# A two-layer hybrid transformer step: products, gates and the last expert's tail in another order

### What does this kernel compute?

```python
for l in range(DEPTH):                      # two layers, 256 tokens, width 1024, float32
    proj = h @ w_in[l]
    u, hq, hf, hi, hg, cq, ckv, kidx, widx, gates = jnp.split(proj, split_at, axis=-1)
    y_ssm = s5_branch(u, ...)
    y_hg = hgrn2_branch(hq, hf, hi, hg, ...)
    y_att = dsa_branch(cq, ckv, kidx, widx, ...)      # top 64 keys of an index score, softmax
    g = sigmoid(gates).reshape(bsz, seq, 3, D_MODEL)
    mixed = g[:, :, 0] * y_ssm + g[:, :, 1] * y_hg + g[:, :, 2] * y_att
    h = layer_norm(ALPHA * h + mixed @ w_o[l], ln_g[l, 0], ln_b[l, 0])
    ffn = swiglu(h, ...) if l == 0 else moe_ffn(h, router, wg, wu, wd)   # layer 2: 8 experts, top 2
    h = layer_norm(ALPHA * h + ffn, ln_g[l, 1], ln_b[l, 1])
```

### What does the change do?

Gates 0, 1, 3, 4 and 5 of layer 2 are divided into high and low parts, the low part by GpSimd. The glu product `ys` is made by VectorE instead of GpSimd, and the branch products stand in another order. The `w_o` product finishes one token block before it begins the next. The router's chain has fewer operations, and the first evacuations and splits around it change places. At the turn between experts one split (`g`, 0, 1) goes behind `y_h` and `y_l`. The last group's transpose goes into the down product before it. In the last expert the last down products and the scattering go by column half. The last layer norm is reordered, and VectorE loads the overflow count ahead of the expert loop.

```diff
@@ divided()
+            early = tuple((("gate", l, c), "lq" if c == 4 else "pT") for c in (0, 1, 3, 4, 5)) if l > 0 else ()
...
-                (("wout", l, 2, 0), "lq"), (("wout", l, 2, 1), "qT"), (("wout", l, 0), "pT"),
+                (("wout", l, 2, 0), "lq"), (("wout", l, 2, 1), "kv"), (("wout", l, 0), "qT"),
@@ GpSimd
+            def low_by_pool(*name):
+
+                n, (m, home) = job_at[name], div_at[name]
+                pool.wait_ge(S("high_made"), m + 1)
+                pool.tensor_tensor(low[n % RAW], raw[n % RAW], high[home].bitcast(F32), ALU.subtract
+                                   ).then_inc(S("low_by_pool"), 1)
...
+                else:
+                    for c in (0, 1, 3, 4, 5):
+                        low_by_pool("gate", l, c)
...
-                taken(pool, "glu", l)
-                pool.wait_ge(S("gelu"), L)
-                pool.tensor_tensor(ys, yg, ysig, ALU.mult).then_inc(S("ssm_out"), 1)
...
+                    pool.wait_ge(S("sel"), 1)
                     for tb in range(TB):
                         pool.wait_ge(S("ht_l"), tb + 1)
                         pool.tensor_scalar(h_t[:, tb, :], h_t[:, tb, :], ALPHA, 0.0, ALU.mult, ALU.add
@@ ScalarE, expert()
                     else:
-                        hi_e(x, "d", g, 0), hi_e(x, "d", g, 1)
+                        hi_e(x, "d", g, 0)
                         evac_e(x, et_h[g % 2], "t", g, src=by(P), frees=False)
+                        hi_e(x, "d", g, 1)
                 if not x.last:
                     gathered(x)
-                    hi_e(x, "g", 0, 0, ahead=1), hi_e(x, "g", 0, 1, ahead=1)
+                    hi_e(x, "g", 0, 0, ahead=1)
                 act.wait_ge(S("gslot"), x.it + 1)
                 for i in range(2):
                     act.activation(y_h[:, 512 * i:512 * i + 512], x.full(act, "y", i)[:, :], ACT.Copy,
                                    scale=gslot[:, 0:1]).then_inc(S("y_h"), 1)
                 if not x.last:
-                    hi_e(x, "u", 0, 0, ahead=1)
+                    hi_e(x, "g", 0, 1, ahead=1), hi_e(x, "u", 0, 0, ahead=1)
@@ TensorE
-                y_attention(0), y_attention(1)
+                y_attention(0), y_attention(1), y_attention(2)
                 pe.wait_ge(S("ys_low"), L)
-                y_ssm(0), y_attention(2), y_ssm(1), y_attention(3), y_ssm(2), y_ssm(3)
+                y_ssm(0), y_attention(3), y_ssm(1), y_ssm(2), y_ssm(3)
 
                 for pr in range(2):
-                    for kh in range(2):
-                        w = parts(("wo", l, 2 * pr + kh), 4)
-                        for tb in range(TB):
-                            b = bank_for("wo", l, 2 * pr + tb) if kh == 0 else bank[plan[("wo", l, 2 * pr + tb)][0]]
+                    for tb in range(TB):
+                        b = bank_for("wo", l, 2 * pr + tb)
+                        for kh in range(2):
+                            w = parts(("wo", l, 2 * pr + kh), 4)
@@ TensorE, down_e()
+                by_column = x.last and g == GR_MOE - 1
...
+                for m in range(4):
+                    half, i = (m % 2, m // 2) if by_column else (m // 2, m % 2)
...
+                    if g == GR_MOE - 2 and (half, i) == (0, 1):
+                        turned_e(x, g + 1)
...
-                x.taken(pe, "y", 0), x.taken(pe, "y", 1)
-                for q in range(4):
+                x.taken(pe, "y", 0)
+                if not x.last:
+                    x.taken(pe, "y", 1)
+                for q in scatter_order(x):
@@ VectorE, mixer
-                dve.wait_ge(S("ys_high"), L)
-                dve.tensor_tensor(ys_l, ys, ys_h.bitcast(F32), ALU.subtract).then_inc(S("ys_low"), 1)
+                dve.wait_ge(S("gelu"), L)
+                taken(dve, "glu", l)
+                dve.tensor_tensor(ys, yg, ysig, ALU.mult).then_inc(S("ssm_out"), 1)
...
-                two_branches(0), two_branches(1), all_branches(0)
-                two_branches(2), mixed_rest(0), all_branches(1)
-                two_branches(3), mixed_rest(1), all_branches(2)
+                two_branches(0)
+                dve.wait_ge(S("ys_high"), L)
+                dve.tensor_tensor(ys_l, ys, ys_h.bitcast(F32), ALU.subtract).then_inc(S("ys_low"), 1)
+                two_branches(1)
                 low_part("wo", l, 1)
-                mixed_rest(2), all_branches(3)
+                two_branches(2), all_branches(0)
+                two_branches(3), mixed_rest(0)
+                all_branches(1), all_branches(2), mixed_rest(1)
+                all_branches(3), mixed_rest(2)
+                low_part("wo", l, 2)
                 mixed_rest(3)
-                low_part("wo", l, 2)
@@ VectorE, router
-                link(dve.tensor_tensor(tmp, src, wide(rs[:, m, :], (P, TB, NE)), ALU.is_equal))
-                link(dve.tensor_tensor(tmp, tmp, r8b, ALU.mult))
+                dve.scalar_tensor_tensor(tmp[:, 0, :], src[:, 0, :], rs[:, m, 0:1], r8, ALU.is_equal, ALU.mult)
+                link(dve.scalar_tensor_tensor(tmp[:, 1, :], src[:, 1, :], rs[:, m, 1:2], r8, ALU.is_equal, ALU.mult))
...
-            link(dve.tensor_scalar(rank, b[:, 0:TB * NE].rearrange("p (b e) -> p b e", e=NE), 1.0, None, ALU.add))
-            link(dve.tensor_reduce(cur[:, 3:4], b[:, 2 * NE:3 * NE], AX_X, ALU.max))
-            link(dve.tensor_tensor(rank, rank, msk, ALU.mult))
-            link(dve.tensor_scalar(rank, rank, -1.0, None, ALU.add))
-            dve.tensor_copy(over_i, cur[0:1, 3:4]).then_inc(S("over_ready"), 1)
-            taken_by(("rank",), dve.memset(cur[:, 0:1], 0.0))
+            link(dve.scalar_tensor_tensor(rank, b[:, 0:TB * NE].rearrange("p (b e) -> p b e", e=NE), 1.0, msk,
+                                          ALU.add, ALU.mult))
@@ VectorE, expert()
                 if not x.last:
                     gathered(x)
-                    lo_e(x, "g", 0, 0, ahead=1), lo_e(x, "g", 0, 1, ahead=1)
+                    lo_e(x, "g", 0, 0, ahead=1)
...
                 if not x.last:
-                    lo_e(x, "u", 0, 0, ahead=1)
-                for q in range(4):
+                    lo_e(x, "g", 0, 1, ahead=1), lo_e(x, "u", 0, 0, ahead=1)
+                for q in scatter_order(x):
@@ VectorE, ahead of the experts
-            select_expert(link), select_places(link)
+            for tb in range(TB):
+                link(dve.tensor_scalar(sel[:, tb, :], places[:, 0:CAP], rank[:, tb, 0:1], None, ALU.is_equal))
+            dve.sem_inc(S("sel"), 1)
+            link(dve.tensor_reduce(cur[:, 3:4], b[:, 2 * NE:3 * NE], AX_X, ALU.max))
+            dve.tensor_copy(over_i, cur[0:1, 3:4]).then_inc(S("over_ready"), 1)
+            taken_by(("rank",), dve.memset(cur[:, 0:1], 1.0))
+            lo_e(Expert(0, None), "u", 0, 0)
             dve.wait_ge(S("h_scaled"), TB)
+            dve.wait_ge(S("over_ready"), 1)
+            most = dve.value_load(over_i[0:1, 0:1], min_val=0, max_val=T)
             run_pass(dve, 0, pass_start, expert)
-            dve.wait_ge(S("over_ready"), 1)
-
-            with dve.If(dve.value_load(over_i[0:1, 0:1], min_val=0, max_val=T) > CAP):
+            with dve.If(most > CAP):
@@ VectorE, last layer norm: both bn_aggr, then both subtractions of the mean, then both scalings
```

More of the change, by code:

```diff
@@ L313, in hybrid_kernel @@
         over = sb("over", [P, 8])
+        places = sb("places", [P, P])
         over_i = sb("over_i", [1, 1], I32)
@@ L355, in divided @@
         def divided(l):
+            early = tuple((("gate", l, c), "lq" if c == 4 else "pT") for c in (0, 1, 3, 4, 5)) if l > 0 else ()
             return (
-                (("u", l), "pT"), (("hq", l), "kv"), (("hf", l), "pT"), (("hv", l), "kv"),
+                (("u", l), "pT"), (("hq", l), "kv"), (("hf", l), "pT"), (("hv", l), "kv"), *early,
                 (("gate", l, 9), "pT"), (("gate", l, 10), "qT"), (("gate", l, 11), "pT"),
-                (("wout", l, 2, 0), "lq"), (("wout", l, 2, 1), "qT"), (("wout", l, 0), "pT"),
+                (("wout", l, 2, 0), "lq"), (("wout", l, 2, 1), "kv"), (("wout", l, 0), "qT"),
                 (("wo", l, 0), "ssm"), (("wo", l, 1), "hT"), (("wo", l, 2), "pT"), (("wo", l, 3), "lq"))
-        N_DIV = len(divided(0))
-        div_at = {name: (N_DIV * l + i, home) for l in range(DEPTH) for i, (name, home) in enumerate(divided(l))}
+        div_at = {name: (m, home) for m, (name, home) in enumerate(divided(0) + divided(1))}
+        by_pool = [name for name in div_at if name[0] == "gate" and name[2] < 9]
+        pool_at = {name: m for m, name in enumerate(by_pool)}
+        dve_at = {name: m for m, name in enumerate(n for n in div_at if n not in pool_at)}
         def wide(ap, shape):
@@ L465, in taken, with scatter_order @@
                 eng.wait_ge(bank_free[b], n + 1)
+        def scatter_order(x):
+            return (0, 2, 1, 3) if x.last else (0, 1, 2, 3)
         def run_pass(eng, second, start, body):
@@ L845, in _ @@
                 evac(hv, ("hv", l), by(256))
+                if l > 0:
```

(105 more changed lines are left out.)

11 lines of the change are left out of this document (8 added, 3 removed).

### What does the profiler show before the change?

One profiled execution on the slowest core, in us unless ns is written; L12 is line 12 of the kernel. 1 busy time (PEld: TensorE's weight loads), 2 busy tenths in 40 slices (PEclk: granted clock), 3 DMA queues, 4 the chain that ended last, 5 costly groups with the idle time before them and its releaser, 6 DMA issues.

```text
span 1722.7 us, 23738 instructions
## 1 busy us (share of the span) xinstructions
PE 1669.3 (97%) x8895; PEld 1417.0 (82%) x8895; DVE 1338.8 (78%) x1217; ACT 990.1 (57%) x866; POOL 299.9 (17%) x395
## 2 busy tenths in 40 slices
PE   8999899999999999999999999999999999999994
PEld 8887879999888788788888888888888888888883
DVE  4778774454566877698888888898898888898895
ACT  4224334443321443577777777777777777776772
POOL 7817510890400751000000000000000000000000
PEclk9999999999999898899999999999999999999997
DMA  8431375555444136599899899999999999998990
GB/s 277 146 124 56 123 239 191 182 187 174 136 125 140 60 123 216 197 372 377 316 367 378 318 364 359 341 357 357 348 363 348 354 368 326 371 368 326 355 377 36
DMA packets 224705, 454.10 MB, mean 264 GB/s; under 512 B 7323, under 2 KB 69837, under 8 KB 224637
## 3 DMA queue, kind: packets, MB, share of 16 engines
q1 hardware_dynamic: 223024, 448.33, 73.1%
q0 software_dynamic: 1504, 4.82, 1.0%
q10 hardware_dynamic: 108, 0.03, 0.0%
HBM read 452.09 MB, written 1.05 MB: 263 GB/s over the span
## 4 chain that ended last, share of the span: by engine, by line
PE 87%; DVE 4%; POOL 3%; issue 2%; ACT 2%; DMA 0%; DVEq 0%; POOLq 0%; SPq 0%; ACTq 0%
PE bank L1027 80%; PE bank L1463 2%; PE bank L1530 1%; ACT split L801 1%; PE bank L1107 1%; PE bank L1251 1%; PE bank L1261 1%; DVE y_l L1971 1%; PE bank L1549 1%; PE bank L1550 0%; PE bank L1114 0%; POOL ys L743 0%; POOL stat L656 0%; DVE h_t L1623 0%; DVE stat L1613 0%
## 5 line engine op out<-in xcount | busy, mean ns | idle before, releaser
L1609 DVE TENSOR_TENSOR split<-raw,split 128x2048 fp32r<-128x2048 f32 x336 | 768.5, 2291 | 111.2 <-ACT split L801 106.8
L801 ACT ACTIVATE split<-raw 128x2048 fp32r<-128x2048 f32 x336 | 645.2, 1923 | 198.9 <-PE bank L1027 198.9
L1027 PE MATMUL bank<-split,xe_h 128*128 128x512 f32 x1792 | 576.0, 393 | 1.1 <-DVE xe_l L1936 1.1
L1027 PEld LDWEIGHTS bank<-split,xe_h 128*128 128x128 f32 x1792 | 337.2, 188 | 72.7 <-DVE split L1609 2.0
L1027 PE MATMUL bank<-split,xe_l 128*128 128x512 f32 x896 | 349.5, 390 | 0.0
L1027 PE MATMUL bank<-split,et_h 128*128 128x512 f32 x896 | 286.7, 391 | 3.2 <-DVE et_l L1957 2.1
L655 POOL TENSOR_SCALAR stat<-stat 128x1 f32<-128x1 f32 (+1 forms) x10 | 1.9, 194 | 1161.8 <-DVE stat L1617 1157.1
L1027 PEld LDWEIGHTS bank<-split,et_h 128*128 128x128 f32 x896 | 169.1, 189 | 38.9 <-DVE et_l L1957 2.3
L1027 PEld LDWEIGHTS bank<-split,xe_l 128*128 128x128 f32 x896 | 168.9, 188 | 33.6
L1027 PE MATMUL bank<-split,et_l 128*128 128x512 f32 x448 | 175.1, 391 | 0.0
L1601 DVE TENSOR_TENSOR split<-raw,split 128x2048 fp32r<-128x2048 f32 x33 | 79.2, 2402 | 80.8 <-ACT split L793 80.7
(11 more groups left out here) (407 smaller groups left out, 2274.9 us busy)
## 6 DMA issues: line engine op xcount, KB each, us to landing
raw<-in_moe_w_gate_dram SPq DMA_DIRECT2D x112, 1024.0 KB, 5.6
raw<-in_moe_w_up_dram SPq DMA_DIRECT2D x112, 1024.0 KB, 6.2
raw<-in_moe_w_down_dram SPq DMA_DIRECT2D x112, 1024.0 KB, 5.6
raw<-in_w_in_dram SPq DMA_DIRECT2D x36, 1024.0 KB, 5.2
raw<-in_ffn_w_gate_dram SPq DMA_DIRECT2D x11, 1024.0 KB, 5.3
raw<-in_ffn_w_up_dram SPq DMA_DIRECT2D x11, 1024.0 KB, 5.4
raw<-in_ffn_w_down_dram SPq DMA_DIRECT2D x11, 1024.0 KB, 5.0
raw<-in_w_o_dram SPq DMA_DIRECT2D x8, 1024.0 KB, 5.0
```

Source lines behind the costliest of these rows:

```text
L801: act.activation(whi[(N_SPLIT + j) % SPLIT], raw[s], ACT.Copy).then_inc(S("hi_full"), 1)
L1027: ins = pe.matmul(dst, lhs, rhs, start=start, stop=stop)
L1609: dve.tensor_tensor(wlo[m], raw[s], whi[m].bitcast(F32), ALU.subtract).then_inc(S("lo_full"), 1)
```

### How fast was the old version?

| | |
|---|---|
| time, median of 3 runs | 1723.06 us (1722.95 to 1724.53) |
| the profiled execution's own time, and its span | 1724.44 us, 1722.7 us |
| TensorE busy (PE) | 1669.3 us, 97% of the span |
| VectorE busy (DVE) | 1338.8 us, 78% |
| ScalarE busy (ACT) | 990.1 us, 57% |
| GpSimd busy (POOL) | 299.9 us, 17% |
| granted TensorE clock, mean | 0.985 of full speed |
| chain that ended last | PE 87%, DVE 4%, POOL 3%, issue 2%, ACT 2% |
| TensorE's longest wait from 520 to 890 us | 2.3 us, for `gates` of VectorE (L1785) |
| TensorE's wait for `y_l` at the turn from expert 0 to 1 | 0.45 us |

### Did it help?

The kernel needs nearly the same time, 0.41% less.

The changed kernel took 1715.66 us (median of 14 runs, 1713.51 to 1719.48), the kernel before 1723.01 us (median of 14, 1717.79 to 1726.82): 7.3 us less, ratio 0.9959 with a 95% interval of 0.995 to 0.9969.

The account below looks back on a forecast made before the run. TensorE was taken to bound the kernel nearly everywhere. Gates -3, mixers -7, router -2, turns +8 and tail -5 summed to -9 us: 1714 us, range 1705 to 1724 us.

Parts of the forecast that it names:

- The move at the turn: At seven turns between experts, ScalarE's and VectorE's later splits make TensorE wait: about 1.1 us each, 8 us lost.
- Five divided gates: Layer 2's gates: TensorE takes 5.85 us instead of 7.10 us per gate, saving 6.3 us, of which 3 us are kept.
- GpSimd's contention: GpSimd's subtractions, estimated at 5 us each, run beside VectorE's level chain and leave 3 us of the gates' 6.3 us.
- strongest way to slower: GpSimd's subtractions hold VectorE in levels and top-k search, up to 5 us each: 10 us loss, 1727 us with the turns.
- The mixers: In each layer's mixer, ys leaves GpSimd and block 1's sum need not queue: about 3.5 us per layer, 7 us gained.
- the router: Ahead of the experts, a shorter chain gives some 4 us, less VectorE's wait for GpSimd's scaling: net 2 us gained.
- The router's scaling of `h_t` by GpSimd: In the router, VectorE waits for this scaling before the first gathered tokens; counted within the router's net 2 us.
- The tail: From the last expert to the end: gap, norm order, column halves and earlier transpose together gain 5 us.
- the gap ahead of the last norm: At the kernel's end, the 3.83 us ahead of the last norm shrink by about 2 us.
- the norm's order: In the last layer norm, the new order gives 1.2 us.
- the column halves and the earlier transpose: In the last expert, working by column half and transposing earlier give 2 us together.

### Why the forecast held in the sum, and which sizes were off

The main cause of the measured outcome: the changed kernel wins about 16 us elsewhere and gives 8.7 us back at the seven turns between experts, where a split was moved behind the scaled outputs. With that split alone put back the kernel took 1706.97 us against 1715.66 us, and TensorE's waits for VectorE's splits fell from 10.7 to 0.7 us, while those for the scaled outputs came back (0.7 to 3.9 us). The forecast was 1714 us (9 us less) with a range from 1705 to 1724 us; measured were 1715.66 us (7.3 us less). That the sum came so near is in part luck: about 3 of the 7.3 us come with TensorE's clock, which the forecast had no term for. Executions of the kernel before with a mean granted clock of 0.989 or more had a median of 1719.58 us, 4.2 us above those of the changed kernel at the same clock; the others, 23 of 38 with 0.982 to 0.988, had 1724.11 us, and none of the changed kernel's 14 fell below 0.988. Which part of the change keeps the clock up is open: of the kernels with one part put back only that with the old `w_o` loops ran at 0.986 to 0.988 throughout, and none fell to 0.985.

- *The move at the turn was forecast as a loss of 8 us, 1.1 us at each of seven turns.* Right in mechanism: VectorE, which is busy for 88% of the time here, idles while ScalarE's later split is made, and its split of the second up chunk starts 1.78 us later (forecast 1.75 us). It cost 1.25 us per turn (8.7 by 7; the experts lie 1.28 us further apart in the traces), and TensorE waited in two places, not in one: 0.39 us for the moved split and 1.06 us for that of the up chunk. The wait of 0.45 us that the move takes away is seen in TensorE's list of waits, what it delays only in the timeline of the engine that has the least slack.
- *Five divided gates were forecast as 6.3 us, of which GpSimd's contention leaves 3 us.* With the gates straight again the kernel took 1720.07 us, so they bring 4.4 us. TensorE's waits that they cause are 1.8 us: 0.46 us behind each of two stopped levels and 0.9 us for one of GpSimd's low parts. The contention is as forecast in kind: VectorE stood still for 4.3 us three times. Its size was taken too large, because VectorE's slack in the level chain and the top-k search hid part of it. This is also why the forecast's strongest way to slower, 10 us lost to GpSimd, did not come.
- *The mixers were forecast at 7 us for both layers and the router at 2 us.* In the two traces layer 1 gained 4.36 us, and layer 2 from its attention product to the first expert 3.35 us: 7.7 us instead of 9. More than half of it lies in the busy time of the same matmuls (2.3 us in layer 1, 3.5 us in layer 2, where the clock was 0.95 of full speed against 0.92) and not in waits, so a part of the 7.7 us is the clock. This is the step that was too large: in layer 2 the mixer up to the end of the `w_o` product took 78.8 us as before (78.9 us), and the whole gain, 3.3 us, lies in the norm and the router behind it. The `w_o` order, which finishes one token block before it begins the next, is worth 3.2 us (with its old loops the kernel took 1718.84 us); it frees block 1's sum from block 0's norm, as argued, but TensorE now waits 2.9 us for the mixed low parts, which the forecast left out. Giving the glu product `ys` to VectorE instead of GpSimd ended the 2.3 us wait ahead of the ssm branch, as argued; but the high parts that went ahead of the sigmoid let VectorE's low parts collide with GpSimd's last two gelu products (3.21 and 2.53 us instead of 1.30), and TensorE waits 1.8 us for them. In layer 2 the way from the attention product to the glu product grew from 33.3 to 35.6 us. With ScalarE's old order around the sigmoid put back alone the two products took 1.30 us again and the kernel 1713.94 us, but the wait for the mixed low parts grew from 2.9 to 4.3 us; whether this collision costs anything in the end stays open.
- *The router's scaling of `h_t` by GpSimd was forecast to stand ahead of the first gathered tokens.* It does: 4.11 us on the chain, after the selection matrix `sel`. The forecast had it in its 2 us for the router; with the norm ahead of it the stretch shrank from 27.0 to 23.8 us.
- *The tail was forecast at 5 us*: 2 us from the gap ahead of the last norm, 1.2 us from the norm's order, 2 us from the column halves and the earlier transpose. With the whole tail put back the kernel took 1720.00 us, so it brings 4.3 us. The gap shrank by only 0.94 us (3.83 to 2.89): loading the count early spares the load; what fills the rest of the gap, in which the branch stands, no run shows. The last norm, from its first line to the end of its last scaling, saves 0.75 us instead of 1.2 (6.72 to 5.97 us). The 2.1 us wait for `et_l`, the low part of the last transpose, went, but the split that was moved behind it is waited for by 0.7 us, and `y_l` by 0.7 us.

The Trainium skill, page "SBUF — State Buffer", section "SBUF: two separate sides", says that the pair of ports which VectorE and GpSimd share is "an **exclusive lock**, not a bandwidth split", held for the whole instruction by whichever starts first. The runs agree: 0.42 us of work took 4.75 us beside GpSimd's instruction of 4.71 us, and 1.50 us beside pieces of about 1.3 us. The search's max and replace steps beside the same subtractions kept their 0.28 to 0.30 us.

What is left open: the router and the rest of the mixers were not run alone, and each of the three measured parts (gates 4.4, `w_o` order 3.2 and tail 4.3 us) is a difference of two medians whose runs spread by 3 to 6 us. Reckoned from the kernel before that ran beside them, gates and `w_o` order come out 1.6 us larger (6.0 and 4.8 us) and the turns 1.6 us smaller (7.1 us). The three sum to 11.9 us of the 16 us won (7.3 + 8.7). Of the other 4 us some 3 us are the clock, by the comparison at equal clocks, so that by the medians about 1 us is left for the router and the rest of the mixers together. With parts that may each be 1.6 us off, these runs cannot tell that from nothing, nor say how much the router won.

### What carries over to other kernels?

Before moving an instruction behind another to end a wait, write down the order of the engine that has the least slack and see where it will idle: a wait of 0.45 us was taken away here, and each turn became 1.25 us longer. An engine of small load can still stop a loaded one: give GpSimd work that reads SBUF where VectorE works from PSUM or has slack, and expect the rest of a long GpSimd instruction to be added to VectorE's when that reads two operands from SBUF. Size the parts by putting them back one at a time, since a sum that fits says little about its terms, and compare executions at the same granted clock: here the clock made some 3 of 7.3 us.

### What did the runs show of the hardware?

- A GpSimd subtraction of 128x2048 (4.5 to 4.7 us) stopped VectorE's next product of two SBUF operands (0.42 us became 4.75 us) and a float32 compare with one SBUF operand (0.23 us became 4.40 us), while max and replace ran on at their usual times (0.28 to 0.30 us).
- Cutting it into pieces made the engines take turns: three VectorE instructions of 1.50, 1.38 and 1.38 us, and 5.0 to 5.7 us for the four pieces. The predicated copy out of PSUM that began beside the last piece kept its usual 1.34 us for two.
- Same matmuls, another clock: 185 matmuls took 38.8 us at a granted clock of 1.00 and 42.1 us at a mean of 0.88, so one pair of traces misjudged a stretch by some 3 us.
- With the value of the branch loaded ahead of the loop and not behind it, VectorE's gap behind the loop was 2.89 us instead of 3.83 us.
- The kernel before ran at a mean granted clock of 0.982 to 0.988 in 23 of 38 executions (median 1724.11 us) and at 0.989 or 0.990 in 15 (1719.58 us).
